# The first weight tile and the first token tile, each loaded by two queues

## The edit

The first weight tile and the first token tile are cut into partitions 0 to 63 and 64 to 127. SyncE's queue loads the first halves, ScalarE's queue the second, ahead of `gains`. Token tile 8 follows on SyncE's queue as before. Those who wait for the two tiles wait for both halves (32 instead of 16).

```diff
+ROW_HALVES = 1
+HALF_P = P // 2
...
             if k < KT:
-                eng.wait_ge(dma["wk"][k], 16)
+                eng.wait_ge(dma["wk"][k], 32 if k < ROW_HALVES else 16)
...
+        def wait_tokens(eng, n):
+
+            use, slot = divmod(X_POS[n], X_SLOTS)
+            eng.wait_ge(dma["x"][slot], 16 * (use + (2 if slot < ROW_HALVES else 1)))
+
+        def load_rows_half(eng, half, name, slot, dst, src):
+
+            rows = slice(HALF_P * half, HALF_P * (half + 1))
+            eng.dma_start(dst[rows], src[rows]).then_inc(dma[name][slot], 16)
...
-            for k in range(KT):
+            load_rows_half(sp, 0, "wk", 0, weight_rows(0), io["wk"][0])
+            load_rows_half(sp, 0, "x", 0, x_raw[:, 0, :], io["xT"][0][:, 0:BANK])
+            load_x(KT)
+            for k in range(1, KT):
                 load_weights(k)
                 load_x(k)
-                if k == 0:
-                    load_x(KT)
...
+            load_rows_half(act, 1, "wk", 0, weight_rows(0), io["wk"][0])
+            load_rows_half(act, 1, "x", 0, x_raw[:, 0, :], io["xT"][0][:, 0:BANK])
             act.dma_start(gains[:], io["gains"]).then_inc(dma["gains"][0], 16)
```

More of the change, by code:

```diff
@@ L499, in _ @@
                 at = X_POS[KT + k]
-                pool.wait_ge(dma["x"][at % X_SLOTS], 16 * (at // X_SLOTS + 1))
+                wait_tokens(pool, KT + k)
                 nc.gpsimd.tensor_scalar(xog[:, k, :], x_raw[:, at % X_SLOTS, BANK - TAIL:], gains[:, 0, k:k + 1], None,
@@ L911, in x_high @@
                 at = X_POS[n]
-                act.wait_ge(dma["x"][at % X_SLOTS], 16 * (at // X_SLOTS + 1))
+                wait_tokens(act, n)
                 A(x_hi[:, HT * h:HT * (h + 1), k, :], x_raw[:, at % X_SLOTS, :].rearrange("p (t n) -> p t n", n=P), ACT.Copy,
```

## The computation

```python
h = rmsnorm(x, norm1_g[l])
proj = h @ w_in[l]                       # x: 1024 x 1024, keys and values: 512 columns each
c_a, c_g, p_in, q, k, v = jnp.split(proj, split_at, axis=-1)
...
mix = jnp.concatenate([y_conv, y_pool, y_attn], axis=-1)
x = x + mix @ w_out[l]
h2 = rmsnorm(x, norm2_g[l])
val, gate = jnp.split(h2 @ ffn_up[l], 2, axis=-1)
gate = jax.nn.gelu(causal_dwconv(gate, ffn_dw_w[l], ffn_dw_b[l]), approximate=False)
x = x + (val * gate) @ ffn_down[l]
return rmsnorm(x, final_g)
```

## The kernel as it stood

| | before |
|---|---|
| median of the timed runs | 270.29 us (269.62 to 272.24) |
| time of the profiled execution | 270.75 us |
| its span, slowest core (all cores) | 268.6 us (265.7 to 268.6) |
| TensorE busy | 260.4 us, 97% |
| VectorE busy | 184.5 us, 69% |
| ScalarE busy | 141.1 us, 53% |
| mean granted TensorE clock, by core | 0.994 to 0.999 of full speed |
| TensorE's share of the chain that ended last | 95% |
| DMA's share of that chain (the first token tile) | 3% |

### One profiled run, no edit

How to read it: one execution, slowest core, us unless ns; L and a number is a source line. 1 busy time by engine, 2 the same in 40 slices (tenths; PEclk the granted TensorE clock), 3 DMA queues, 4 the chain that set the end, 5 groups by cost and what they waited for, 6 DMA issues and landing times.

```text
span 268.6 us, 4201 instructions; the slowest of 8 cores (265.7 to 268.6 us)
## 1 busy us (share of the span) xinstructions
PE 260.4 (97%) x1654; PEld 227.3 (85%) x1654; DVE 184.5 (69%) x318; ACT 141.1 (53%) x224; POOL 30.7 (11%) x46
## 2 busy tenths in 40 slices
PE   8799999999999999999999999999999999999991
PEld 8688888899977777868889999889889988999980
DVE  1674534696899999985200459498786996878863
ACT  3764385726016566738620653491764357545733
POOL 1102410448080000030000030000000000000000
PEclk9999999999999999999999999999999999999998
DMA  5999999969401424208999479918999999993002
GB/s 102 319 238 271 305 338 307 332 194 329 130 13 68 156 78 156 60 21 259 294 343 344 172 234 341 307 62 247 319 329 309 328 328 346 316 320 134 2 0 78
DMA packets 19043, 59.29 MB, mean 221 GB/s; under 512 B 2000, under 2 KB 4432, under 8 KB 18384
## 3 DMA queue, kind: packets, MB, share of 16 engines
q1 hardware_dynamic: 18736, 58.75, 68.3%
q10 hardware_dynamic: 288, 0.27, 0.3%
HBM read 58.49 MB, written 0.52 MB: 220 GB/s over the span
## 4 chain that ended last, share of the span: by engine, by line
PE 95%; DMA 3%; ACT 1%; issue 0%; DVE 0%; SPq 0%; DVEq 0%; ACTq 0%
PE psum L571 39%; PE psum L577 16%; PE psum L809 15%; PE psum L641 7%; PE psum L778 6%; PE psum L699 3%; PE psum L738 3%; DMA x_raw<-in_xT 3%; PE psum L673 2%; PE psum L838 1%; PE psum L685 1%; PE psum L720 0%; PE psum L609 0%; PE psum L676 0%; PE psum L874 0%
## 5 line engine op out<-in xcount | busy, mean ns | idle before, releaser
L1297 DVE TENSOR_TENSOR val_lo<-val_raw,val_hi 128x1024 fp32r<-128x1024 f32 (+1 forms) x24 | 26.0, 1131 | 25.7 <-ACT val_hi L1062 25.7
L809 PE MATMUL psum<-x1g,gate_w 128*128 128x130 f32 x352 | 41.3, 275 | 0.0
L809 PEld LDWEIGHTS psum<-x1g,gate_w 128*128 128x128 f32 x352 | 40.6, 191 | 0.4
L571 PE MATMUL psum<-w_hi,x_hi 128*128 128x512 f32 x64 | 26.1, 408 | 0.0
L577 PE MATMUL psum<-x_hi,w_hi 128*128 128x512 f32 x64 | 24.6, 391 | 1.4 <-ACT x_hi L913 1.4
L571 PE MATMUL psum<-w_hi,x_lo 128*128 128x512 f32 x64 | 25.0, 391 | 0.0
L571 PE MATMUL psum<-w_lo,x_hi 128*128 128x512 f32 x64 | 25.0, 390 | 0.0
L577 PE MATMUL psum<-x_lo,w_hi 128*128 128x512 f32 x64 | 24.9, 389 | 0.0
L577 PE MATMUL psum<-x_hi,w_lo 128*128 128x512 f32 x64 | 24.9, 389 | 0.0
L1062 ACT ACTIVATE val_hi<-val_raw 128x1024 fp32r<-128x1024 f32 (+1 forms) x24 | 21.6, 976 | 0.0
L1271 DVE TENSOR_TENSOR_SCAN keep<-keep 128x1024 f32<-128x1024 f32 (+1 forms) x9 | 20.3, 2254 | 0.2 <-ACT keep L970 0.2
(11 more groups left out here) (176 smaller groups left out, 509.7 us busy)
## 6 DMA issues: line engine op xcount, KB each, us to landing
gate_w<-in_gate_w SPq DMA_DIRECT2D x22, 512.0 KB, 10.6
val_raw<-in_val_w SPq DMA_DIRECT2D x5, 2048.0 KB, 14.4
own_w<-in_own_w SPq DMA_DIRECT2D x10, 512.0 KB, 14.3
down_raw_a<-in_down_w SPq DMA_DIRECT2D x10, 512.0 KB, 6.2
down_raw_b<-in_down_w SPq DMA_DIRECT2D x10, 512.0 KB, 7.7
x_raw<-in_xT SPq DMA_DIRECT2D x16, 256.0 KB, 8.4
wk_raw<-in_wk SPq DMA_DIRECT2D x8, 256.0 KB, 8.5
xn_a<-in_xn SPq DMA_DIRECT2D x4, 512.0 KB, 8.1
```

The source lines that it names most:

```text
L571: ins = mm(dst, lhs[a], rhs[b], start=(first and n == 0), stop=(last and n == 2), **check)
L809: ins = mm(bank[4 + m % 2][:, i * 256:i * 256 + EXT], gate_w[:, (f + i) % TT, k, :], x1g[:, k, :], start=(k == 0 and i == 0), stop=(k == K ...
L1297: tt(val_lo[:, k, 0:n], val_raw[:, g % 2, k, 0:n], val_hi[:, k, 0:n].bitcast(F32), ALU.subtract).then_inc(s["val_low"], 1)
```

## On the chip

New time over old: 1.0135, so slower.

| | before | after |
|---|---|---|
| median of the timed runs | 270.50 us (269.61 to 272.31, 6 runs) | 274.88 us (273.97 to 275.38, 6 runs) |
| ratio | 1 | 1.0135, 95% interval 1.0091 to 1.018 |
| profiled execution | 270.75 us | 273.97 us |
| its span, slowest core (all cores) | 268.6 us (265.7 to 268.6) | 271.9 us (270.5 to 271.9) |
| TensorE busy, slowest core | 260.4 us | 261.8 us |

A forecast was written before the change was run, and what follows sets the result against it. TensorE's first real matmul at 8.82 us, awaiting x_hi, was taken to bound the kernel. With gains at about 6.8 us, x_hi starts at 7.5 instead of 8.04 us: 270.3 - 0.5 = 269.8 us, range 268.3 to 271.4 us.

The forecast's parts named there:

- What bounds the kernel: TensorE's first real matmul at 8.82 us: no waits after it, so whatever moves it moves the end by as much.
- When gains lands: ScalarE's queue: gains issued at about 1.6 us, landing at about 5.2 us unhindered, about 6.8 us behind the halves.
- its case for a loss: Queues share the slow start: gains lands at about 8.1 us, w_hi precedes x_hi, TensorE starts at 9.5 us; 271.0 us.
- The gain from two queues: First two tiles: asked for about 0.4 us sooner, perhaps overlapping in the slow first 6.7 us; x_hi 1 to 2 us earlier.

## Afterwards

### Why the prediction was wrong

The prediction gave 269.8 us in a range of 268.3 to 271.4 us and a chance of 0.05 for a loss of over 1%. The kernel took 274.88 us, against 270.50 us before, at a ratio of 1.0135. **The main cause: gains, the 8 KB that ScalarE must have before it can split any tile, is now issued third on ScalarE's queue, at 1.96 instead of 0.74 us, and releases ScalarE at 9.34 instead of 4.44 us on the slowest core. TensorE then starts 1.81 us later and, after an idle time of 3.3 us, runs its first 156 matmuls in 37.18 instead of 35.69 us, at a granted clock of 0.66 from 10 to 15 us.** The two add up to the 3.30 us between the spans of the profiled executions; the medians lie 4.4 us apart, and the executions that were not the fastest show a lower mean clock.

Gains is not the whole of the later start. In the profiled executions, on the mean of the cores, TensorE started at 7.2 us before and at 9.8 us after the change. With gains issued first again and the split kept it started at 8.3 us, and the kernel took 272.07 us. So 1.5 of the 2.6 us are gains' place, and 1.1 us are the split itself, whose halves land later than most whole tiles did.

- **What bounds the kernel: right in part.** It said that TensorE waits for nothing after its first real matmul, so that what moves this matmul moves the end by as much, and nothing else can. After the change TensorE again has only that one long wait, and all of the longer start arrives at the end. But the end moved by 3.30 us where the start moved by 1.81 us.
- **When gains lands: wrong, and the step that failed first.** The prediction took 5.2 us if nothing stood in its way and 6.8 us behind the two half tiles, and even its case for a loss had 8.1 us. It measured 9.3 us. The issue came at 1.96 instead of the 1.6 us forecast, as the two halves took 0.56 and 0.59 us to issue, not 0.41 us each. The estimate added the 3.6 us that gains took when it was issued at 0.74 us, and looked for delay in its own queue and in the halves, not in the whole tiles that SyncE issues behind them. With the halves left out, whole tiles on SyncE's queue and gains alone on ScalarE's but issued at 2.27 us, it still released ScalarE only at 8.8 to 9.7 us, and the kernel took 275.37 us, ratio 1.0213. So being late is enough: 1.5 us later at the issue was about 5 us later at the landing, with SyncE's tiles under way on the DMA engines meanwhile. That those tiles are what delays it is the reading that fits; how the engines take turns was not measured. The Trainium skill (DMA: Bandwidth & Descriptors, Issuing engines are not separate DMA queues) says that transfers issued by different engines end up on the same 16 DMA engines and interleave there; the trace agrees, with 6.5 to 7.4 us for 8 KB that had nothing ahead of it in its own queue.
- **The clock: missing from the sum.** Every matmul was counted at the old pace, also in the case for a loss, which put TensorE's start at 9.5 us and the time at 271.0 us. The start was 10.6 us, and the first 156 matmuls behind that wait took 1.49 us more. With 26 instead of 14 warm-up products and gains still late, seven of the eight cores kept their clock in the profiled execution (35.4 to 35.7 us for the 156 matmuls), and the kernel took 272.43 us, ratio 1.0095: most of what the clock takes comes back when TensorE is kept busy, and the late start stays.
- **The gain from two queues: it isn't there.** The prediction let the split bring x_hi forward by 1 to 2 us where nothing else stands in the way. In the changed kernel the last half of the token tile landed at 8.9 us on the slowest core, where the whole tile had landed at 8.0 us, so even with gains at 6.8 us x_hi could not have started at the 7.5 us of the forecast. With gains put back to the front and the split kept, the token tile did end the wait, and x_hi started at 7.2 to 8.0 us, where the kernel before had it at 8.0 us on the slowest core and by 5.2 us on four others. That kernel's ratio was 1.0095; on two of its eight cores the clock fell. With 20 warm-up products as well, so that no core lost its clock, it took 270.72 us, ratio 1.0032, and every one of its runs was slower than every run of whole tiles with the same warm-up (270.31 us). The change moves the same bytes, and no sign of faster flow in the first 5 us was seen (69 to 78 GB/s with the split and gains first, 70 to 167 GB/s before).
- **What stays open:** why the split halves complete later than a whole tile on most cores. The trace shows two things. The halves of the token tile go out at 1.33 and 1.38 us (1.38 and 1.72 us with gains first) where the whole one did at 1.18 us, and each half takes 0.5 to 0.9 us to issue, where a whole tile took 0.4 us. Both together are less than the 1 to 2 us seen. How the loss divides between late gains, clock and split is known from the traces of single executions only. The ratios of the runs, 1.0135, 1.0095 and 1.0032, come from different sets of runs, and the first two have intervals that overlap. The kernel before took 270.50 us beside the changed kernel and 269.48 us beside the experiments, so that by ratio gains' place is worth 0.4% and by the times themselves 2.8 us, 1.0%.

### What to carry to other kernels

Before a transfer is put ahead of another on a queue, ask which of the two the consumer needs first to do anything at all: a small table that every later step waits for belongs at the very front, however few bytes it has. Do not price a small transfer by what it took while the DMA engines were empty, as an issue 1.5 us later landed 5 us later here. And when an idle stretch of TensorE ahead of dense work grows, put the clock in the sum: here 1.5 us for 3.3 us of idleness, and 2.7 us (38.43 against 35.7 us) for 3.9 us on the worst core seen, with whole tiles and gains issued at 2.27 us.

### What the runs showed of the hardware that was not expected

- An 8 KB load took 1.6 to 2.3 us to land when first on its queue next to half tiles and 3.1 to 3.9 us next to whole ones. It took 5.8 to 7.3 us, by core, when issued at 1.96 to 2.14 us behind two half tiles, and 6.5 to 7.4 us when issued at 2.27 us with nothing ahead in its queue. Issued at 1.64 us on the other queue, behind 512 KB of whole tiles, it took 4.2 to 6.3 us.
- The length of TensorE's wait alone did not decide whether the clock fell. After 1.82 us (a core of the changed kernel) and 1.83 us (a core of the kernel with the split and gains issued first) it fell; after 2.33 us on another core of that second kernel it stayed full (35.67 us for the 156 matmuls). On all 15 cores that had waited 2.4 to 4.7 us it fell.
- The same 14 warm-up products took 4.7 to 6.3 us from core to core, so a warm-up of a fixed number of products leaves a gap on one core and none on the next.
- Half a tile did not land sooner than a whole one. The first token tile, 256 KB on one queue, landed at 4.9 to 8.0 us; cut into two halves of 128 KB on two queues, its last half landed at 5.6 to 8.9 us (changed kernel) and 7.1 to 7.9 us (gains issued first).
